# Background weight loads of 128 partitions issued as 120 and 8, in a fused decoder layer

## The chip, the cores and the metric

The kernel runs on one core of a Trainium2 chip, in fp32 throughout. The metric is the device time of one execution in microseconds. The kernel before the change took 1419.83 us, the median of three runs (1419.16 to 1420.77 us).

## The reference

One post-norm hybrid decoder layer for 512 tokens of width 1024:

```python
q, k, v, gu, gv = split(x @ w_in)
attn = rms_norm(stick_breaking_attention(q, k, v))
gm = rms_norm(gmlp_spatial_gating(gelu(gu), gelu(gv)))
x = layer_norm(ALPHA * x + concat(attn, gm) @ w_out)
x = layer_norm(ALPHA * x + peer(x))      # the long part
gate = sigmoid(x @ w_gate + b_gate)
x = layer_norm(ALPHA * x + gate * (p @ w_proj))
```

`peer` retrieves experts by product keys. For each token and each of 8 heads a query (`x @ wq`) is scored against two sets of 128 sub-keys, and 16 of the 16,384 experts are chosen. Each has a row u and a row v of 1024 numbers. The output is the sum over 8 x 16 experts of `gate * gelu(u . x) * v`.

## The kernel before

The tokens are four tiles of 128, one token to a partition. The expert part is cut into 32 units, one for a tile and a head (`UNITS`), of 16 experts each. Unit u, expert c is gather n = 16 u + c: GpSimd issues an indirect DMA at L737 (`gather`) that fetches one row `uv` (u and v side by side, 8 KiB) for each of the 128 tokens, 1 MiB in all. There are 554 such DMAs, as some are torn in two, where the two halves of their place aren't neighbours, and the last ones are cut shorter.

The rows land in a ring of 14, later 16, places of 4 KiB per partition at the front of `arena`, the one large buffer in which nearly everything lives. A gather waits until its places are free (`wait_place`). When it has landed, DVE forms the dot product u . x (L1970), ACT the gelu (L1580, L1583) and the row v scaled by it (L1592), and PE adds the scaled row into PSUM through an identity matrix (L1331). Then the v part of the place is free; the u part is free after the dot product.

Everything else runs in the shadow of this stream, step by step, by tables written out by hand (`HALF_AT`, `Z_AT`, `OUT_AT`, `TAIL_AT`): the projections of the other three tiles, their attention, the output projection, and the tail with `w_gate` and `w_proj`.

SyncE (SP) issues every ordinary load and store, in one order written out by hand. The startup loads come first: x, w_gv, w_k, w_q, w_v, w_gu, then at L624 the first `wq` (weights of one head, 1 MiB, 8 KiB to a partition), the sub-keys, w_out, xT. Behind them come the background loads, each after a wait until its buffer is free:

- `load_wq` (L658) loads the weights of a head into one of seven homes, some of them cut into pieces of 2 or 4 KiB per partition. It is called for units 3, 4, 1, 2, 6 and 5 early on, for 7 and 16 later, and for 23 and 21 in the tail.
- L673 and L675 load the two halves of `w_out` (2 MiB each) for the other three tiles.
- L684 loads `w_gate` (4 MiB, 32 KiB to a partition), L689 the embedding `pT`, L696 the two halves of `w_proj` (512 KiB each).

Each DMA adds 16 to its semaphore when it has landed. PE waits for `wq` in `query` (L999), for `wout_in` in the projection pieces, for `tail_in` in `weight_sums` and for `proj_in` in `embedding_product`. One line carries a count of loads:

```python
pe.wait_ge(wq_in[b], 16 * len(wq_homes[b]) * wq_load(u)[1])
```

Of the kernel before, what the change touches and what calls it, by code (L numbers as in the profile page):

```python
# [15 lines left out]
P = 128  # L16
D = 1024
S = 512
NT = S // P
KD = D // P  # L20
# [17 lines left out]
assert PART_STEP * U_LIFE % PARTS == PARTS - 1  # L38
FIRST_PART = 8
LANDINGS = 8  # L40
GRP = 2
OUT_PIECES = ((0, 512), (512, 832), (832, 1024))
LAST_COLS = (0, 288, 576, 864, D)
# [12 lines left out]
A, G_, H, V, R, L, E = range(7)  # L56
UNITS = ([(0, 0, A), (0, 1, A), (0, 2, A), (0, 3, L), (0, 4, R), (0, 5, E), (0, 6, A), (0, 7, G_)]
         + [(1, 7, G_), (1, 6, A), (1, 5, E), (1, 3, L), (2, 3, L), (2, 5, E), (2, 4, R), (1, 4, R)]
         + [(1, 2, V), (3, 3, L), (3, 5, E), (3, 4, R), (1, 0, H), (1, 1, R), (2, 1, R), (2, 0, H)]
         + [(2, 7, G_), (2, 2, V), (2, 6, A), (3, 2, V), (3, 6, A), (3, 7, G_), (3, 0, H), (3, 1, R)])  # L60
# [154 lines left out]
def wq_load(u):  # L215

    n, held, last, before, fresh = 0, None, None, None, False
    for v in [0] + QUERIES[:Q_NO[u]]:
        if UNITS[v][2] == UNITS[u][2]:
            fresh = UNITS[v][1] != held  # L220
            if fresh:
                n, held, before = n + 1, UNITS[v][1], last
            last = v
    return fresh, n, before
# [29 lines left out]
def build(nc, a, out):  # L254
    ctx = ExitStack()
    with ctx:
# [64 lines left out]
        w_k, w_q, w_v, w_gu = take(4096), take(4096), take(4096), take(4096)  # L321
        w_late = arena[:, at[0] - 8192:at[0]]
        subk = take(PH * 2 * NKEY)
        wq_a = take(KD * QD)
# [6 lines left out]
        wq_l = take(KD * QD)  # L331
# [70 lines left out]
        w_outA = w_v.rearrange("p (c n) -> p c n", c=WB)  # L402
        w_outG = w_gu.rearrange("p (c n) -> p c n", c=WB)
# [175 lines left out]
        def _(sp):  # L579
# [7 lines left out]
            def load_gv(i):  # L587
# [4 lines left out]
                else:  # L592
                    for k in range(k0, k1):
                        sp.dma_start(w_gv[k], a["w_gv"][:, AW * k:AW * (k + 1)].rearrange("p (b n) -> p b n", b=WB))\
                            .then_inc(wgv_in[i], 16)

            def load_part(dst, name, loaded, i):
                part = slice(i * D // len(loaded), (i + 1) * D // len(loaded))
                sp.dma_start(dst.rearrange("p (b n) -> p b n", b=WB)[:, :, part],
                             a[name].rearrange("p (b n) -> p b n", b=WB)[:, :, part]).then_inc(loaded[i], 16)  # L600
# [20 lines left out]
            load_parts(w_gu, "w_gu", wgu_in)  # L621
            sp.dma_start(gA[:, :], a["gA"][:, :]).then_inc(gain_cols_in, 16)
            sp.dma_start(gG[:, :], a["gG"][:, :]).then_inc(gain_cols_in, 16)
            sp.dma_start(wq_a.rearrange("p (k n) -> p k n", k=KD), a["wq"][0]).then_inc(wq_in[A], 16)  # L624
            sp.dma_start(subk[:, 0:2 * NKEY], a["subk"][:, 0:2 * NKEY]).then_inc(subk0_in, 16)
            for i, (c0, c1) in enumerate(WOUT_PARTS):
                sp.dma_start(w_out0[:, c0:c1, :], a["w_out"][:, c0:c1, :]).then_inc(wout0_in[i], 16)
# [8 lines left out]
            def load_wq(u, parts=slice(None)):  # L636
                b = UNITS[u][2]
                fresh, n, before = wq_load(u)
                if not fresh:
                    return  # L640
                if before is not None:
                    sp.wait_ge(q_done, Q_NO[before] + 1 if before else 1)
                elif b == G_ and parts.start is None:
                    sp.wait_ge(gm_ready, NT)
                elif b == G_:
                    sp.wait_ge(piece_done, piece_of(1, 3) + 1)
                elif b == H:
                    sp.wait_ge(run_added, 1)
                    sp.wait_ge(piece_done, piece_of(2, 3) + 1)
                elif b == E:  # L650
                    sp.wait_ge(piece_done, PIECES.index(("q", 3)) + 1)
                elif b == V:
                    sp.wait_ge(slot_free, ASIDE[0] + 1)
                elif b == R:
                    sp.wait_ge(out0_done, 2)
                ends = list(itertools.accumulate(home.shape[-1] for home in wq_homes[b]))
                for home, end in list(zip(wq_homes[b], ends))[parts]:
                    sp.dma_start(home, a["wq"][UNITS[u][1]].rearrange("p k n -> p (k n)")[:, end - home.shape[-1]:end])\  # L658
                        .then_inc(wq_in[b], 16)

            def store(t, i):
                for j in range(2):
# [7 lines left out]
            for u in (4, 1, 2, 6, 5):  # L670
                load_wq(u)
            sp.wait_ge(piece_done, 13)
            sp.dma_start(w_outG, a["w_out"][:, 4:8, :]).then_inc(wout_in[1], 16)  # L673
            sp.wait_ge(piece_done, NP)
            sp.dma_start(w_outA, a["w_out"][:, 0:4, :]).then_inc(wout_in[0], 16)  # L675
            load_wq(7, slice(None, 2))
            load_wq(7, slice(2, None))
            load_wq(16)
# [2 lines left out]
            for p in (piece_of(NT - 1, 7), piece_of(NT - 1, 8)):  # L681
                sp.wait_ge(piece_taken[p % 2], p // 2 + 1)
            sp.dma_start(b_gate[0:1, :], a["ple_bgate"][:, :]).then_inc(gain_in, 16)
            sp.dma_start(w_gate, a["w_gate"][:, :, :]).then_inc(tail_in, 16)  # L684
            sp.wait_ge(q_done, Q_NO[17] + 1)
            for i, name in enumerate(("ln2_g", "ln2_b")):
                sp.dma_start(gain_rows[i * KD:(i + 1) * KD, :], a[name][0, :].rearrange("(k n) -> k n", k=KD))\
                    .then_inc(gain_in, 16)
            sp.dma_start(pT, a["pT"][:, :, :]).then_inc(tail_in, 16)  # L689
            for dst, name in ((ln2_g, "ln2_g"), (ln2_b, "ln2_b")):  # L690
                sp.dma_start(dst[0:1, :], a[name][:, :]).then_inc(ln2_in, 16)
            load_wq(23)
            load_wq(21)
            sp.wait_ge(slot_free, ASIDE[1] + 1)
            for k in range(2):
                sp.dma_start(w_proj[k], a["w_proj"][:, k, :]).then_inc(proj_in, 16)  # L696
            sp.wait_ge(q_done, Q_NO[30] + 1)
            sp.wait_ge(gate_done, 2)
            for dst, name in ((ln3_g, "ln3_g"), (ln3_b, "ln3_b")):
# [96 lines left out]
        def _(pe):  # L796
# [199 lines left out]

            def query(u):
                t, h, b = UNITS[u]
                pe.wait_ge(wq_in[b], 16 * len(wq_homes[b]) * wq_load(u)[1])  # L999
                pe.wait_ge(score_used, EARLY[u][0] + 2 if u in EARLY else u)  # L1000
                if t == 0:
                    pe.wait_ge(x1T_ready, 2)
                else:
                    wait_taken(piece_of(t, 7))
                    wait_taken(piece_of(t, 8))
                if u > 1:
                    pe.wait_ge(qs_ready, Q_NO[u] - 1)
                for half in range(2):
                    for k in range(KD):
                        i = mm(ps[:, 7, half * P:(half + 1) * P], wq[b][k][:, half * P:(half + 1) * P],  # L1010
                               x1T[t][:, k, :], start=(k == 0), stop=(k == KD - 1))
                i.then_inc(q_done, 1)
# [80 lines left out]
            for j in range(2):  # L1093
                pe.wait_ge(pre_ready, j + 1)
                transposes((4, 7)[j], x1_0, j).then_inc(pre_tr, 1)
            pe.wait_ge(wq_in[A], 16)
            pe.wait_ge(pre_cols_ready, 1)
            for j in range(2):
                for half in range(2):
# [49 lines left out]
            def out_piece(t, i):  # L1149

                p = piece_of(t, i)
                bank = piece_bank(p)
                wait_taken(p - 2)
                if i == 0:
                    pe.wait_ge(attn_sq, TILE_LAST[t] + 1)
                    sum_squares(bank, asq, 0)
                    pe.wait_ge(gm_sq, t + 1)
                    sum_squares(bank, gsq[t - 1], 1).then_inc(piece_done, 1)
                elif i in (1, 3):
                    if i == 1:  # L1160
                        pe.wait_ge(gm_kept, t + 1)
                        pe.wait_ge(wout_in[1], 16)
                    project_half(bank, gmT[t], w_outG, i // 2).then_inc(piece_done, 1)
                elif i in (2, 4):
                    if i == 2:
                        pe.wait_ge(attn_kept, TILE_LAST[t] + 1)
                        pe.wait_ge(wout_in[0], 16)
                    project_half(bank, attnT[t], w_outA, i // 2 - 1).then_inc(piece_done, 1)
                elif i in (5, 6):
                    first_norm_rows(bank, 1, i - 5).then_inc(piece_done, 1)  # L1170
                else:
                    block_transposes(bank, x1[t], i - 7).then_inc(piece_done, 1)
# [18 lines left out]
            def weight_sums(j, k0):  # L1191

                if k0 == 0 and j == 0:
                    pe.wait_ge(tail_in, 16 * 2)
                    pe.wait_ge(cols_kept, 1)
                    pe.wait_ge(x_scaled, 2 * NT - 1)
                for k in range(k0, k0 + 2):
                    mm(ps[0:2, 4 + j, :], gcols[:, k, :], w_gate[:, k, j * HALF:(j + 1) * HALF],
                       start=(k == 0), stop=False, skip_group_check=True)
                if k0 == KD - 2:  # L1200
                    mm(ps[0:2, 4 + j, :], iota16[0:1, 0:2], b_gate[0:1, j * HALF:(j + 1) * HALF],
                       start=False, stop=True, skip_group_check=True).then_inc(sums_done, 1)
# [40 lines left out]
            def embedding_product(i, j, bank):  # L1243
                t = TAILS[i]
                if i == 0 and j == 0:
                    pe.wait_ge(proj_in, 16 * 2)
                for k in range(2):
                    m = mm(ps[:, bank, :], pT[:, k, t * P:(t + 1) * P],
                           w_proj[k][:, j * HALF:(j + 1) * HALF], start=(k == 0), stop=(k == 1))
                m.then_inc(embedding_done, 1)  # L1250
# [1030 lines left out]
```

## Time and profile before

| | |
|---|---|
| median of three runs | 1419.83 us |
| the profiled execution, its time | 1420.48 us |
| its span, first to last instruction | 1418.7 us |
| busy: PE, DVE, ACT, POOL | 81%, 76%, 71%, 44% |
| moved by DMA | 582.00 MB, 410 GB/s over the span |

The profile is of one execution. Times in it are microseconds from the start of the span. PE is TensorE, DVE VectorE, ACT ScalarE, POOL GpSimd; SPq is SyncE's queue, which issues DMAs. The DMA share is the mean busy share of the core's sixteen DMA engines. A row such as `arena<-in_wq` names the buffer written and the tensor read.

### The profile page before, as it was taken

The page shows a single profiled execution, that of the slowest core. Times are in us where ns is not written, and L with a number is a line of the kernel's source. Part 1 is how long each engine was busy: PE and PEld are TensorE (multiplying, and loading weights), DVE is VectorE, ACT ScalarE, POOL GpSimd, SP SyncE. Part 2 cuts the span into 40 slices and gives each one's busy share as a digit, 9 for nine tenths or more (in the row PEclk, how much of TensorE's full clock was granted, in tenths as well). Part 3 has the DMA queues.
Part 4 walks back from the last instruction along what each step waited for, and adds up shares of the span by engine and source line. Part 5 has one row for each costly group of instructions (what it writes and reads, how often), then busy time and mean ns, then how long its engine had stood idle before and what let it go on. Part 6 is the DMA issues. An engine that isn't in the chain of part 4 may idle for free.

```text
span 1418.7 us, 19770 instructions
## 1 busy us (share of the span) xinstructions
PE 1143.8 (81%) x6884; PEld 886.1 (62%) x6884; DVE 1080.2 (76%) x2602; ACT 1007.1 (71%) x1770; POOL 623.3 (44%) x570
## 2 busy tenths in 40 slices
PE   9999999998679887787657887887677767876666
PEld 4567787676677777666556466765565546555545
DVE  1488867778778887778766668878888788878867
ACT  2245768679878978877756777778777877778663
POOL 1044444344544554545433444444555454544450
PEclk9999999999889999998867998898768977888788
DMA  9899999999999999999999999999999999999993
GB/s 350 313 377 426 420 426 425 427 425 424 399 427 405 425 422 425 426 426 424 433 421 424 426 425 425 416 426 426 425 427 425 426 425 426 426 426 426 426 421 117
DMA packets 94255, 582.00 MB, mean 410 GB/s; under 512 B 10206, under 2 KB 15750, under 8 KB 31563
## 3 DMA queue, kind: packets, MB, share of 16 engines
q0 software_dynamic: 79328, 536.91, 90.3%
q1 hardware_dynamic: 14826, 43.83, 8.0%
q8 instruction: 54, 0.88, 0.2%
q14 instruction: 47, 0.38, 0.1%
HBM read 578.60 MB, written 2.10 MB: 409 GB/s over the span
## 4 chain that ended last, share of the span: by engine, by line
DMA 44%; PE 25%; DVE 17%; ACT 7%; issue 5%; POOL 2%; SPq 0%; POOLq 0%; DVEq 0%; ACTq 0%
DMA arena<-in_uv,ids 43%; DVE arena L1970 8%; PE ps L1331 8%; ACT arena L1592 3%; PE ps L1144 3%; PE ps L809 2%; PE ps L1010 2%; PE ps L802 2%; POOL arena L737 2%; PE ps L819 1%; PE ps L1221 1%; ACT actv L1583 1%; ACT L1640 1%; ACT L1632 1%; DVE cands L1839 1%
## 5 line engine op out<-in xcount | busy, mean ns | idle before, releaser
L737 POOL DMA_INDIRECT arena<-in_uv,ids x554 | 618.2, 1116 | 729.5 <-DVE hid L1970 364.1
L1331 PE MATMUL ps<-ident,arena 128*128 128x128 f32 x4076 | 615.4, 308 | 255.5 <-ACT arena L1592 252.6
L1331 PEld LDWEIGHTS ps<-ident,arena 128*128 128x128 f32 x4076 | 526.5, 158 | 362.6 <-ACT arena L1592 324.0
L1970 DVE CUSTOM_DVE_ANT_1 arena<-arena 128x1024 f32<-128x1024 f32 x384 | 468.2, 1224 | 184.4 <-DMA arena<-in_uv,ids 181.1
L1592 ACT ACTIVATE arena<-arena,actv 128x1024 f32<-128x1024 f32 x511 | 572.9, 1140 | 10.1
L1580 ACT ACTIVATE gel<-hid 128x1 f32<-128x1 f32 (+1 forms) x410 | 81.3, 198 | 275.0 <-DVE hid L1970 262.9
L1970 DVE CUSTOM_DVE_ANT_0 arena<-arena 128x1024 f32<-128x1024 f32 x128 | 155.3, 1223 | 61.0 <-DMA arena<-in_uv,ids 59.8
L1583 ACT ACTIVATE actv<-gel,gates 128x1 f32<-128x1 f32 x512 | 139.8, 292 | 13.3
L1010 PE MATMUL ps<-arena 128*128 128x128 f32 x992 | 120.5, 281 | 0.0
L1010 PEld LDWEIGHTS ps<-arena 128*128 128x128 f32 x992 | 118.5, 199 | 0.0
L1144 PE MATMUL ps<-arena 128*128 128x384 f32 x192 | 65.9, 486 | 0.0
L1221 PE MATMUL ps<-arena 128*128 128x512 f32 (+2 forms) x160 | 59.0, 516 | 0.0
L1632 ACT ACT_TABLE_LOAD x45 | 57.7, 1283 | 0.8
L1640 ACT ACT_TABLE_LOAD x45 | 57.7, 1283 | 0.8
L1144 PEld LDWEIGHTS ps<-arena 128*128 128x128 f32 x192 | 34.6, 190 | 19.1
L958 PE MATMUL ps<-arena 128*128 128x512 f32 x96 | 45.5, 618 | 0.6 <-DVE arena L1980 0.4
L1970 DVE DVE_READ_ACCUMULATOR2_ANT hid<- 128x1 f32 x512 | 42.3, 83 | 0.0
L1221 PEld LDWEIGHTS ps<-arena 128*128 128x128 f32 x160 | 29.1, 196 | 20.4 <-issue 18.1
L958 PEld LDWEIGHTS ps<-arena 128*128 128x128 f32 x96 | 18.5, 202 | 19.8 <-issue 18.4
L809 PE MATMUL ps<-arena 128*128 128x512 f32 x64 | 29.4, 599 | 1.2 <-ACT arena L1489 0.7
L802 PE MATMUL ps<-arena 128*128 128x512 f32 x64 | 28.9, 594 | 0.0
L1839 DVE TENSOR_TENSOR cands<-cands,topf 128x512 f32<-128x512 f32 x31 | 21.5, 692 | 1.1
(267 smaller groups left out, 1026.7 us busy)
## 6 DMA issues: line engine op xcount, KB each, us to landing
arena<-in_wq SPq DMA_DIRECT2D x9, 1024.0 KB, 9.2
arena<-in_uv,ids POOLq DMA_INDIRECT x554, 10.3
arena<-in_w_out SPq DMA_DIRECT2D x2, 2048.0 KB, 11.9
arena<-in_w_gate SPq DMA_DIRECT2D x1, 4096.0 KB, 17.2
arena<-in_w_out SPq DMA_DIRECT2D x3, 1024.0 KB, 13.1
arena<-in_w_k SPq DMA_DIRECT2D x4, 512.0 KB, 8.3
arena<-in_w_q SPq DMA_DIRECT2D x2, 1024.0 KB, 10.2
arena<-in_w_v SPq DMA_DIRECT2D x2, 1024.0 KB, 10.4
```

Source lines behind the costliest of these rows:

```text
L737: nc.gpsimd.indirect_dma_start(out=dst, out_offset=None, in_=a["uv"][:, :], in_offset=bass.IndirectOffsetOnAxis(ap=ids[:, u % 4, c:c + 1], ...
L958: i = mm(ps[:, bank, :], src[:, c, :], w[:, c, j * HALF:(j + 1) * HALF], start=(c == 0), stop=(c == WB - 1))
L1010: i = mm(ps[:, 7, half * P:(half + 1) * P], wq[b][k][:, half * P:(half + 1) * P], x1T[t][:, k, :], start=(k == 0), stop=(k == KD - 1))
L1144: i = mm(ps[:, piece_bank(p), 0:REST], w[:, b * D + k * P:b * D + (k + 1) * P], xT[:, k, :], start=(k == 0), stop=(k == KD - 1), skip_grou ...
L1221: m = mm(ps[:, bank, place:place + c1 - c0], acc[t][:, k * P:(k + 1) * P], w_gate[:, k, c0:c1], start=(k == 0 and place == 0), stop=(k == ...
L1331: i = mm(ps[:, run_bank(r) + k // 4, (k % 4) * P:(k % 4 + 1) * P], v_row(u, c)[:, k * P:(k + 1) * P], ident[:, :], is_transpose=True, star ...
L1580: fn(gel[:, i, cols], hid[:, i, cols], ACT.Gelu).then_inc(gel_ready, cols.stop - cols.start)
L1583: fn(actv[:, i, c:c + 1], gel[:, i, c:c + 1], ACT.Copy, scale=gates[:, i, c:c + 1])\
L1592: fn(r, r, ACT.Copy, scale=actv[:, i, c:c + 1]).then_inc(scaled, 1)
L1632: act.preload_act_table_set("natural_log_exp_and_others")
L1640: act.preload_act_table_set("gelu_and_others")
L1970: v.tensor_tensor_reduce(out=r, in0=r, in1=x1[t], scale=1.0, scalar=0.0, op0=ALU.mult, op1=ALU.add, accum_out=hid[:, i, c:c + 1]).then_inc ...
```

## The change

Each load of the list above that covers all 128 partitions, from the first `wq` on, goes through a new helper, which issues it as two DMAs: partitions 0 to 119, and partitions 120 to 127. Both add 16 to the same semaphore, so the waits count 32 to a load. The loads ahead of L624, and those of w_out for the first tile, of the sub-keys, of xT and of the gains, stay as they are.

```diff
+MOST = 120
...
+            def load_split(dst, src, loaded):
+
+                for rows in (slice(0, MOST), slice(MOST, P)):
+                    sp.dma_start(dst[rows, :], src[rows, :]).then_inc(loaded, 16)
...
-            sp.dma_start(wq_a.rearrange("p (k n) -> p k n", k=KD), a["wq"][0]).then_inc(wq_in[A], 16)
+            load_split(wq_a, a["wq"][0].rearrange("p k n -> p (k n)"), wq_in[A])
...
-                    sp.dma_start(home, a["wq"][UNITS[u][1]].rearrange("p k n -> p (k n)")[:, end - home.shape[-1]:end])\
-                        .then_inc(wq_in[b], 16)
+                    load_split(home, a["wq"][UNITS[u][1]].rearrange("p k n -> p (k n)")[:, end - home.shape[-1]:end], wq_in[b])
...
-            sp.dma_start(w_outG, a["w_out"][:, 4:8, :]).then_inc(wout_in[1], 16)
+            load_split(w_gu, a["w_out"][:, 4:8, :].rearrange("p c n -> p (c n)"), wout_in[1])
...
-            sp.dma_start(w_outA, a["w_out"][:, 0:4, :]).then_inc(wout_in[0], 16)
+            load_split(w_v, a["w_out"][:, 0:4, :].rearrange("p c n -> p (c n)"), wout_in[0])
...
-            sp.dma_start(w_gate, a["w_gate"][:, :, :]).then_inc(tail_in, 16)
+            load_split(w_late, a["w_gate"][:, :, :].rearrange("p k n -> p (k n)"), tail_in)
...
-            sp.dma_start(pT, a["pT"][:, :, :]).then_inc(tail_in, 16)
+            load_split(wq_l[:, D:2 * D], a["pT"][:, :, :].rearrange("p k s -> p (k s)"), tail_in)
...
-                sp.dma_start(w_proj[k], a["w_proj"][:, k, :]).then_inc(proj_in, 16)
+                load_split(w_proj[k], a["w_proj"][:, k, :], proj_in)
...
-                pe.wait_ge(wq_in[b], 16 * len(wq_homes[b]) * wq_load(u)[1])
+                pe.wait_ge(wq_in[b], 32 * len(wq_homes[b]) * wq_load(u)[1])
```

The other waits for these semaphores (`wq_in[A]`, `wout_in`, `tail_in`, `proj_in`) are doubled in the same way.

## Rows read from the trace of the kernel before

**Rows 1.** The page: the span, and the DMA share in 40 slices.

```profile
span 1418.7 us, 19770 instructions
DMA  9899999999999999999999999999999999999993
```

**Rows 2.** The page, DMA queues: packets, MB, share of 16 engines.

```profile
q0 software_dynamic: 79328, 536.91, 90.3%
q1 hardware_dynamic: 14826, 43.83, 8.0%
```

**Rows 3.** The page: the chain that ended last, by engine and by line.

```profile
DMA 44%; PE 25%; DVE 17%; ACT 7%; issue 5%; POOL 2%; SPq 0%; POOLq 0%; DVEq 0%; ACTq 0%
DMA arena<-in_uv,ids 43%; DVE arena L1970 8%; PE ps L1331 8%; ACT arena L1592 3%; PE ps L1144 3%; PE ps L809 2%; PE ps L1010 2%; PE ps L802 2%; POOL arena L737 2%; PE ps L819 1%; PE ps L1221 1%; ACT actv L1583 1%; ACT L1640 1%; ACT L1632 1%; DVE cands L1839 1%
```

**Rows 4.** Windows: us, busy (x instructions) by engine, PEclk, DMA share, GB/s.

```profile
70.00:80.00 10.00, 10.00 (x30) 4.84 (x31) 8.72 (x38) 2.24 (x5) 3.91 (x4) 1.00 0.73 262
...
90.00:150.00 60.00, 58.39 (x354) 43.81 (x353) 53.67 (x148) 35.41 (x65) 24.64 (x23) 1.00 1.01 423
150.00:360.00 210.00, 197.59 (x1296) 151.71 (x1295) 159.17 (x382) 161.88 (x270) 93.06 (x85) 0.99 1.01 422
360.00:375.00 15.00, 12.67 (x92) 11.86 (x91) 11.91 (x26) 11.07 (x19) 6.82 (x7) 0.88 1.01 409
...
435.00:455.00 20.00, 19.75 (x124) 14.80 (x123) 19.15 (x41) 17.91 (x29) 11.16 (x10) 1.00 0.97 390
...
900.00:920.00 20.00, 18.92 (x124) 14.52 (x123) 17.86 (x39) 16.64 (x32) 8.96 (x9) 1.00 1.00 413
920.00:1350.00 430.00, 313.69 (x1759) 246.32 (x1757) 350.61 (x838) 323.56 (x583) 210.93 (x185) 0.82 1.01 426
...
1380.00:1395.00 15.00, 10.65 (x55) 8.28 (x54) 10.56 (x19) 10.32 (x22) 5.74 (x5) 0.75 0.61 239
```

**Rows 5.** Waits: who waited for whom, us in total, times, longest.

```profile
DVE arena L1970 <- DMA arena<-in_uv,ids: 240.9, 255, 9.3
...
PEld ps L809 <- DMA arena<-in_w_gv: 1.4, 1, 1.4
```

**Rows 6.** DMA issues: count, KB each, median us from issue to landing.

```profile
arena<-in_wq SPq DMA_DIRECT2D x9, 1024.0 KB, 9.2
...
arena<-in_w_out SPq DMA_DIRECT2D x2, 2048.0 KB, 11.9
arena<-in_w_gate SPq DMA_DIRECT2D x1, 4096.0 KB, 17.2
...
arena<-in_wq SPq DMA_DIRECT2D x2, 512.0 KB, 13.8
arena<-in_wq SPq DMA_DIRECT2D x4, 256.0 KB, 15.8
arena<-in_w_proj SPq DMA_DIRECT2D x2, 512.0 KB, 8.8
...
arena<-in_pT SPq DMA_DIRECT2D x1, 512.0 KB, 7.9
...
arena<-in_gmlp_bs SPq DMA_DIRECT2D x2, 128.0 KB, 10.8
...
cands<-in_gmlp_bs SPq DMA_DIRECT2D x1, 4.0 KB
gA<-in_gA SPq DMA_DIRECT2D x1, 2.0 KB, 12.9
```

**Rows 7.** Timeline of SP's queue: start us, us, what it issues.

```profile
29.06 0.57 SPq L624 DMA_DIRECT2D arena<-in_wq  x1
...
49.25 0.88 SPq L658 DMA_DIRECT2D arena<-in_wq  x1
...
64.65 5.39 SPq L658 DMA_DIRECT2D arena<-in_wq  x2
...
92.98 106.06 SPq L658 DMA_DIRECT2D arena<-in_wq  x3
...
746.49 0.29 SPq L687 DMA_DIRECT2D arena<-in_ln_g  x1
```

More of the change, by code:

```diff
@@ L1095, in _ @@
                 transposes((4, 7)[j], x1_0, j).then_inc(pre_tr, 1)
-            pe.wait_ge(wq_in[A], 16)
+            pe.wait_ge(wq_in[A], 32)
             pe.wait_ge(pre_cols_ready, 1)
@@ L1161, in out_piece @@
                         pe.wait_ge(gm_kept, t + 1)
-                        pe.wait_ge(wout_in[1], 16)
+                        pe.wait_ge(wout_in[1], 32)
                     project_half(bank, gmT[t], w_outG, i // 2).then_inc(piece_done, 1)
@@ L1166, in out_piece @@
                         pe.wait_ge(attn_kept, TILE_LAST[t] + 1)
-                        pe.wait_ge(wout_in[0], 16)
+                        pe.wait_ge(wout_in[0], 32)
                     project_half(bank, attnT[t], w_outA, i // 2 - 1).then_inc(piece_done, 1)
@@ L1193, in weight_sums @@
                 if k0 == 0 and j == 0:
-                    pe.wait_ge(tail_in, 16 * 2)
+                    pe.wait_ge(tail_in, 32 * 2)
                     pe.wait_ge(cols_kept, 1)
@@ L1245, in embedding_product @@
                 if i == 0 and j == 0:
-                    pe.wait_ge(proj_in, 16 * 2)
+                    pe.wait_ge(proj_in, 32 * 2)
                 for k in range(2):
```

## The prediction

> **What bounds the kernel now.** I read the busy shares first, then the DMA queues, the chain, the windows, the waits and the DMA issues. The busy line of the slices shows DMA at nine tenths in all but two slices, and the gathers of expert rows (q0) fill 90.3% of the sixteen DMA engines' span, the loads issued by SP (q1) 8.0%, so 98.3% together [rows 1, 2]. The chain that ended last spends 44% in DMA, nearly all of it in gathers, with PE second at 25% [rows 3]. The windows say it more sharply. The mean busy share of all sixteen engines is 1.00 to 1.01 from 90 us to 1350 us, apart from 0.97 in 435:455 (it goes over 1 because packets overlap a little), and 426 GB/s is the full rate, held over 430 us [rows 4]. DVE, which takes each row as it lands, waits 240.9 us in all for gathers [rows 5]. So from 90 us on the kernel is a stream of bytes through sixteen engines that hardly ever rest. The mean of sixteen leaves no room for one engine that works while fifteen idle. Whoever adds work to an engine here adds it to the end, unless it falls into one of the dips: against 426 GB/s, the stretch 150:360 lost (426-422)/426 x 210 = 2.0 us, 360:375 lost 0.6, 435:455 lost 1.7 and 900:920 lost 0.6 [rows 4].
>
> **The change, part by part.** It touches no compute instruction. The split loads are one of 1 MiB at L624, eight of 1 MiB, two of 512 KiB and four of 256 KiB at L658, two of 2 MiB (L673, L675), w_gate of 4 MiB, pT of 512 KiB and two w_proj of 512 KiB [rows 6]. That is 21 loads and 20.5 MiB, which become 42 DMAs. The same bytes move. What moves is their division over the engines.
>
> *Division.* A load of 128 rows gives each of sixteen engines eight rows. The list of issues gives a landing time for every load of 64 or 128 rows, however small (gA has 2 KB), and none for those of 8 rows or of one [rows 6], so a load of 8 rows isn't run by all sixteen as the others are; I take it as one row on each of eight engines. 120 rows aren't sixteen equal shares, but fifteen times eight. Fifteen engines then have their eight rows as before, one has none of the 120, and eight of the sixteen get a ninth row. Per MiB of load a row is 8 KiB. An engine moves 426/16 = 26.6 GB/s [rows 4], so a row of 8 KiB takes 0.308 us.
>
> By the Trainium skill, page DMA: Bandwidth & Descriptors, section Why a DMA increments its semaphore by 16 and not by 1, a load runs on the largest number of engines up to sixteen that divides its rows, the lowest-numbered ones first. By that rule engines 0 to 7 would carry nine rows, 8 to 14 eight and the last none, and the sum would be the one below. No row here shows which engine has which number.
>
> *Loads behind 90 us.* Of the loads, L624 (29.06 us), the one at 49.25 us and the two from 64.65 us, 4 MiB, are issued before 90 us [rows 7]. 16.5 MiB remain, 8 MiB of them before 360 us: three of L658 from 92.98 us [rows 7], both of w_out and the first 1 MiB that follows them. A ninth row of each costs the eight engines 16.5 x 0.308 = **5.08 us**. These engines never rest, so I take it whole. From below, the dips could swallow a part: 0.6 + 1.7 us of the 2.46 us that the first 8 MiB add, and 0.6 us of the rest, which leaves 2.2 us. I take the whole, since a dip in the mean of sixteen is most likely made by engines that ran ahead, not by the last one, and the last one is what a landing waits for.
>
> *Loads before 90 us.* 4 x 0.308 = 1.2 us at most. I cost it at nothing: the DMA rate is down to 262 GB/s from 70 to 80 us, with PE busy 10.00 of 10 us [rows 4], so it is hidden behind PE. If that cover were gone, it would be 1.2 us.
>
> *The relieved engine.* It has 16.5 x 8 x 0.308 = 40.6 us less to do. A gather lands when the last of its sixteen shares has landed, so this buys nothing unless that engine is the last. The engine will run ahead by as many gathers as are queued and then idle.
>
> *Issue.* An 8-row DMA takes SP 0.29 us [rows 7]; 21 of them are 6.1 us. SP is a queue of its own that waits most of the time, and POOL, which issues the gathers, issues none of these. Behind L624 stand the startup loads, each 0.3 us later. In the waits no PE instruction waits for a load of wq, w_out, w_gate, pT or w_proj, and the longest wait of PE for any load is the 1.4 us for w_gv ahead of all this [rows 5]. Cost nothing; without cover 0.3 us.
>
> *Waits.* The counts are doubled and no wait is added. A load lands later by its ninth row and by gathers' packets that alternate with it: 0.6 us for 8 KiB rows, 2.5 us for the 32 KiB rows of w_gate. Landing took 9 to 17 us [rows 6], and the tail that needs w_gate begins far later. Nothing.
>
> *Sum.* The profiled execution took 1420.48 us, and 5.08 us more is 1425.56 us. The median of the runs is 0.65 us lower than that execution, so I predict 1419.83 + 5.08 = **1424.9 us**.
>
> **The rivals.** First, **the last one is relieved**, the case on the other side. If one engine alone sets the pace and is the one left out of the 120 rows, then what the others idle is its lead as a brake: the four dips (4.9 us) and, in 1380:1395, at most (426-239)/426 x 15 = 6.6 us [rows 4], part of which is just that the stream ends there. Of these 11.5 us the eight longer engines take 5.08 back: 1413.4 us at the least, about 1417 us with half of the tail counted. It decides from the point where that engine's lag at the end exceeds 5.1 us. For it: the rate of the last stretch, 239 GB/s at a busy share of 0.61 [rows 4], leaves room for one straggler. Against it: the 1.00 to 1.01 of all before, and that one engine in sixteen must be the right one. Chance 0.08. By the Trainium skill, same page, section Latency and other measured facts, DMA engines 7 and 15 are usually the slower ones; with 15 relieved, 7 would be among those with nine rows, so that by this rule the time would still go up. No row shows engines apart.
>
> Second, **an even division**. If the 120 rows are spread over sixteen engines as eights and sevens, and the eight single rows fall on those with seven, every engine has the same bytes as now, and the time is 1419.8 us, or 1420.2 with the startup issue. For it: nothing in the rows says that 120 must be fifteen eights. Against it: the missing landing times show that row counts change the number of engines. Chance 0.12. The Trainium skill's same page, section Rules for kernel authors, says that two transfers to disjoint parts of the partitions gain nothing over one, as both use all sixteen engines; taken literally it gives this outcome.
>
> Third, **the dips swallow it**: 1419.83 + 2.2 = 1422.0 us, worked out above. For it: the first dips come right behind the 8 MiB, and PE is busy 197.59 of 210 us in 150:360 [rows 4]. Against it: DMA isn't below 1.01 there. Chance 0.12.
>
> **How the numbers follow.** What a measurement of this kernel can tell from no change is about 0.2%, 2.8 us. The forecast has 0.68 and is over that bound. Within it lie the even division and the swallowed case, 0.24 together. Faster is 0.08. The range goes from the even division, 1420.0 us, to 1427.0 us, which is 1419.83 + 5.08 + 1.2 for the startup + 0.3 for the issue + 0.6 for the spread of single executions; it leaves out the relieved case and little above. The forecast's own range is 1423.0 to 1427.0 us.
>
> **What would show it.** In the profile after, the list of issues should have 21 DMAs of 8 rows without a landing time; if those of 120 rows have none either, they don't run on all sixteen. The bytes stay at 582 MB, the mean rate in 150:360, where 6 of the 16.5 MiB are loaded, falls from 422 by some 4 GB/s, and in 920:1350, where nothing is loaded, it stays at 426. The end of the stream of gathers moves by about 5 us, half of it by 360 us. PE's waits for the split loads stay at nothing. The forecast is wrong if the last gather is issued no later than now, or if the delay is there before 90 us. A time under 1419 us would say that the engine left out was the last one; a new PE wait for wq would say that late loads, not the ninth row, cost the time.

## The result and the profile after

The kernel with the change took 1495.98 us, the median of six runs (1491.29 to 1497.14), against 1419.49 us for the kernel before in as many. The ratio is 1.0532 (95% interval 1.0514 to 1.0550), 76.5 us more. The forecast was 1424.9 us: slower, but by 5 us.

The page of the profile after, first the span, the DMA share and the rate in 40 slices, then the queues, and the split loads in the list of issues:

```profile
span 1494.4 us, 19791 instructions
...
DMA  9999999999999999999999999999999999999993
GB/s 331 305 330 378 421 377 423 323 299 410 396 427 424 425 414 424 427 375 411 426 235 385 383 425 374 374 405 426 422 425 426 427 425 426 426 427 425 426 424 148
DMA packets 94401, 582.00 MB, mean 389 GB/s; under 512 B 10352, under 2 KB 15896, under 8 KB 31709
...
q0 software_dynamic: 79328, 536.91, 88.6%
q1 hardware_dynamic: 14973, 43.83, 10.3%
...
arena<-in_wq SPq DMA_DIRECT2D x9, 960.0 KB
arena<-in_w_out SPq DMA_DIRECT2D x2, 1920.0 KB
arena<-in_w_gate SPq DMA_DIRECT2D x1, 3840.0 KB
```

The same 582.00 MB move and the engines are as busy as they were [rows 1, 2], but the rate isn't what it was. It is 426 GB/s where nothing is loaded beside the gathers, and sinks to as little as 235 in the slices with split loads. The loads' queue (q1) holds the engines for 10.3% of 1494.4 us instead of 8.0% of 1418.7 us, with the same bytes: 154 us instead of 113, 40 us more. The gathers' queue (q0) holds them for 1324 us instead of 1281, 43 us more, though not one gather was changed. So about half of the added engine time lies in the gathers.

The windows of the profile after, in the columns of [rows 4]; the first is for the comparison with [rows 4], the others are the stretches with loads and one without:

```profile
150.00:360.00 210.00, 187.24 (x1152) 141.24 (x1151) 137.77 (x329) 133.79 (x227) 77.95 (x74) 0.94 1.01 374
...
85.00:380.00 295.00, 259.70 (x1585) 195.85 (x1584) 203.78 (x501) 186.76 (x319) 113.20 (x104) 0.95 1.01 373
640.00:680.00 40.00, 32.01 (x164) 23.82 (x165) 25.52 (x67) 24.92 (x45) 14.94 (x14) 0.87 1.01 377
745.00:850.00 105.00, 52.87 (x313) 46.38 (x314) 51.69 (x128) 47.55 (x91) 28.43 (x29) 0.64 1.01 329
900.00:970.00 70.00, 48.56 (x270) 38.63 (x269) 48.02 (x107) 42.84 (x81) 26.88 (x26) 0.75 1.01 371
...
1040.00:1440.00 400.00, 283.00 (x1559) 223.48 (x1558) 326.32 (x780) 301.39 (x542) 197.66 (x172) 0.81 1.01 425
```

The stretches of the kernel before in which the same loads run:

```profile
80.00:340.00 260.00, 253.23 (x1580) 189.47 (x1579) 203.74 (x505) 185.09 (x318) 114.48 (x104) 1.00 1.01 423
600.00:640.00 40.00, 35.78 (x193) 25.54 (x194) 30.37 (x78) 27.47 (x50) 17.31 (x15) 0.91 1.01 425
700.00:780.00 80.00, 50.17 (x315) 43.78 (x314) 50.31 (x124) 47.99 (x90) 27.43 (x28) 0.72 1.01 426
830.00:880.00 50.00, 40.06 (x259) 33.05 (x257) 37.28 (x79) 36.62 (x70) 22.14 (x20) 0.86 1.01 426
```

Against 426 GB/s the four stretches with loads lost 36.7, 4.6, 23.9 and 9.0 us, 74.2 us together, where before they lost 1.9 us. The difference of 72.3 us and a start of the gathers that is 3.2 us later (below) make 75.5 us, and the span grew by 75.7 us. The 400 us without loads ran at 425 GB/s, within 1 us of the full rate. The share stays at 1.01: an engine counts as busy for longer with each packet. The trace keeps every packet's duration. A packet of 8 KiB of a load took 309 ns before and 525 ns after (medians, in 80:340 and 85:380), one of a gather 311 and 339 ns on average. The gathers' own instruction tells of the delay in two lines, before and after (duration, then first and last start):

```profile
L737 POOL DMA_INDIRECT arena<-in_uv,ids x554: 932/938/1990, 74.0 to 1385.4; - x185
```

```profile
L742 POOL DMA_INDIRECT arena<-in_uv,ids x554: 932/937/1980, 77.2 to 1462.7; - x185
```

The stream begins 3.2 us later and its last gather is issued 77.3 us later. DVE's wait for gathers grew from 240.9 us [rows 5], and one wait of DVE for a startup load is new:

```profile
DVE arena L1975 <- DMA arena<-in_uv,ids: 309.6, 259, 20.1
...
DVE arena L1727 <- DMA arena<-in_ln_b: 3.5, 1, 3.5
```

No PE instruction waits for a split load.

### The profile page after: what moved, and what is told of

Read it like the earlier page. It is cut to its first block, busy times and chain, and to the rows that moved or that the text cites. A ratio compares the mean times of both kernels' runs of the same rounds, so it can differ in the third digit from the quotient of the medians.

```text
span 1494.4 us, 19791 instructions
## 1 busy us (share of the span) xinstructions
PE 1167.2 (78%) x6884; PEld 909.5 (61%) x6884; DVE 1079.7 (72%) x2602; ACT 1008.0 (67%) x1770; POOL 617.3 (41%) x570
## 2 busy tenths in 40 slices
DMA packets 94401, 582.00 MB, mean 389 GB/s; under 512 B 10352, under 2 KB 15896, under 8 KB 31709
## 3 DMA queue, kind: packets, MB, share of 16 engines
q1 hardware_dynamic: 14973, 43.83, 10.3%
## 4 chain that ended last, share of the span: by engine, by line
DMA 48%; PE 19%; DVE 16%; ACT 6%; issue 6%; SPq 4%; POOL 2%; POOLq 0%; DVEq 0%; ACTq 0%
DMA arena<-in_uv,ids 46%; PE ps L1336 8%; DVE arena L1975 8%; ACT arena L1597 3%; PE ps L1015 3%; PE ps L1149 2%; POOL arena L742 2%; PE ps L1226 1%; DMA arena<-in_ln_b 1%; ACT actv L1588 1%; PE ps L1203 1%; SPq L636 1%; PE ps L807 1%; SPq L585 1%; ACT L1637 1%
## 5 line engine op out<-in xcount | busy, mean ns | idle before, releaser
L1336 PE MATMUL ps<-ident,arena 128*128 128x128 f32 x4076 | 634.8, 315 | 301.6 <-ACT arena L1597 291.2
L1336 PEld LDWEIGHTS ps<-ident,arena 128*128 128x128 f32 x4076 | 545.5, 163 | 409.0 <-ACT arena L1597 360.5
L1585 ACT ACTIVATE gel<-hid 128x1 f32<-128x1 f32 (+1 forms) x410 | 81.3, 198 | 355.5 <-DVE hid L1975 329.7
L1015 PE MATMUL ps<-arena 128*128 128x128 f32 x992 | 125.1, 288 | 0.0
L1015 PEld LDWEIGHTS ps<-arena 128*128 128x128 f32 x992 | 123.3, 206 | 0.0
L1149 PEld LDWEIGHTS ps<-arena 128*128 128x128 f32 x192 | 35.3, 194 | 19.7 <-issue 1.2
L1226 PEld LDWEIGHTS ps<-arena 128*128 128x128 f32 x160 | 29.1, 195 | 20.9 <-issue 18.7
L963 PEld LDWEIGHTS ps<-arena 128*128 128x128 f32 x96 | 17.6, 193 | 18.7 <-issue 17.2
L1027 PE MATMUL ps<-arena,qs 128*128 128x128 f32 x96 | 16.1, 291 | 9.6 <-ACT qs L1466 9.6
## 6 DMA issues: line engine op xcount, KB each, us to landing
arena<-in_w_out SPq DMA_DIRECT2D x3, 1024.0 KB, 17.3
```

What stands on the lines that cost most here:

```text
L963: i = mm(ps[:, bank, :], src[:, c, :], w[:, c, j * HALF:(j + 1) * HALF], start=(c == 0), stop=(c == WB - 1))
L1149: i = mm(ps[:, piece_bank(p), 0:REST], w[:, b * D + k * P:b * D + (k + 1) * P], xT[:, k, :], start=(k == 0), stop=(k == KD - 1), skip_grou ...
L1226: m = mm(ps[:, bank, place:place + c1 - c0], acc[t][:, k * P:(k + 1) * P], w_gate[:, k, c0:c1], start=(k == 0 and place == 0), stop=(k == ...
L1336: i = mm(ps[:, run_bank(r) + k // 4, (k % 4) * P:(k % 4 + 1) * P], v_row(u, c)[:, k * P:(k + 1) * P], ident[:, :], is_transpose=True, star ...
L1585: fn(gel[:, i, cols], hid[:, i, cols], ACT.Gelu).then_inc(gel_ready, cols.stop - cols.start)
```

## The experiments

**Theories.** Theory P (place): with 120 rows, the engines no longer each write to a part of SBUF of their own. Several write to the same part at once, packets take about twice as long, and the gathers' packets between them are held up too. The Trainium skill, page SBUF — State Buffer, section Door 1: The DMA port swizzle, maps groups of four partitions to sixteen ports, partitions 32 apart to the same one, and a copy's bandwidth goes with the ports that its partitions reach; 128 rows divide over sixteen engines so that each has one port. No run here names an engine or a port. Theory F (fifteen): a load that isn't run by all sixteen engines is slow, or it is the memory side that suffers. Theory T (two): two DMAs on one queue cost. Later a fourth was tested, that loads which land late hold up a query on PE. The runs named m1, m2 and m3 compute nothing of the layer and are one execution each; the others are medians of 4 to 10 executions, against 13 or 14 of the kernel before.

**Two DMAs cut by columns** (e1_columns).

```diff
-                for rows in (slice(0, MOST), slice(MOST, P)):
-                    sp.dma_start(dst[rows, :], src[rows, :]).then_inc(loaded, 16)
+                n = dst.shape[-1]
+                for cols in (slice(0, n * MOST // P), slice(n * MOST // P, n)):
+                    sp.dma_start(dst[:, cols], src[:, cols]).then_inc(loaded, 16)
```

> The same 21 loads are issued as two DMAs each, but cut by columns: 128 partitions with 15/16 of each row, then 128 partitions with the last 1/16. Theory P (place): a load of 120 partitions makes engines write into the same part of SBUF at the same time, so that their packets take twice as long, the gathers' packets too; here every engine keeps the partitions it had, so the time is within 3 us of before (1417 to 1423 us). Theory F (fifteen): a load that runs on fewer than sixteen engines is slow by itself, or on the memory side; here also within 3 us of before. Theory T (two DMAs): it is the pair of DMAs on one queue that costs; here about 1495 us, as with the change.

1421.63 us against 1420.48 us before, ratio 1.0002 (0.9991 to 1.0013). A second DMA for each load costs nothing that can be measured. Theory T is out.

**112 and 16 partitions** (e2_112_16), `MOST = 112` in place of 120.

> The change with 112 and 16 partitions in place of 120 and 8; both numbers divide by sixteen, so all engines have the same bytes as before (7 rows and 1 row). Theory P: engine and partitions no longer match, so packets still take longer: 1450 to 1500 us. Theory F: all sixteen engines are used, so 1417 to 1424 us. Theory T: about 1495 us.

1471.33 us, ratio 1.0359 (1.0326 to 1.0391), 51 us more. Both numbers divide by sixteen, q1 has 15162 packets, 336 = 21 x 16 more than before, so both halves ran on sixteen engines, and the loads are still slow. This speaks against F.

**64 and 64 partitions** (e3_64_64), `MOST = 64`.

> The change with 64 and 64 partitions; each half gives every engine four rows. Theory P: each half reaches only half of the places that 128 partitions reach, so a load takes twice as long: 1450 to 1500 us. Theory F: 1417 to 1424 us. Theory T: about 1495 us.

1478.61 us, ratio 1.0413 (1.0387 to 1.0440), 58 us more. The most even split of rows that there is costs three quarters of what 120 and 8 cost.

**The forms by themselves** (m1_forms). The kernel's body is ten times these lines, with other slices:

```python
for h in range(N):        # N = 6
    sp.dma_start(dst(h, slice(0, 120)), src(h, slice(0, 120))).then_inc(sems[1], 16)
sp.wait_ge(sems[1], 16 * N)
```

> No layer at all: this kernel computes nothing of the reference and writes zeros. It issues six loads of 8 KiB rows back to back, waits for all, and goes on to the next form, with nothing else on the DMA engines. Forms in order: 128 rows; rows 0 to 119; rows 8 to 127; 112; 96; 64; 16 rows into partitions 0 to 15; the same 16 rows into partitions 0, 8, ..., 120; the same into 0, 4, ..., 60; 8 rows. At 26.6 GB/s an engine moves a row in 0.308 us, so six loads of 128 rows take 14.8 us and about 2 us for the wait. Theory P: 120 rows take about 28 us instead of the 14.8 us of eight rows an engine, 64 rows also about 15 us instead of 7.4, 16 rows into neighbouring partitions about 7 us and into partitions 8 apart about 4 us, with the same rows read. Theory F: 120 rows are slow, and the forms on sixteen engines take their bytes' time: 112 rows 12.9 us, 96 rows 11.1 us, 64 rows 7.4 us, both forms of 16 rows 1.8 us, each and about 2 us for the wait. Theory T: every form takes its bytes' time, 120 rows too.

The timeline of SP's queue; each row is one form, and its time runs to the next row's start:

```profile
0.73 3.12 SPq L34 DMA_DIRECT2D big<-in_wq  x6
18.05 2.98 SPq L37 DMA_DIRECT2D big<-in_wq  x6
48.22 3.00 SPq L40 DMA_DIRECT2D big<-in_wq  x6
78.16 3.16 SPq L43 DMA_DIRECT2D big<-in_wq  x6
99.84 3.35 SPq L46 DMA_DIRECT2D big<-in_wq  x6
122.54 3.74 SPq L49 DMA_DIRECT2D big<-in_wq  x6
140.06 2.63 SPq L52 DMA_DIRECT2D big<-in_wq  x6
148.72 3.67 SPq L55 DMA_DIRECT2D big<-in_wq  x6
154.37 3.66 SPq L58 DMA_DIRECT2D big<-in_wq  x6
160.11 1.97 SPq L61 DMA_DIRECT2D big<-in_wq  x6
168.59 2.91 SPq L65 DMA_DIRECT2D out<-zero  x4
```

The packets of 4 bytes count the engines: the six loads of a form have 96 of them, sixteen a load, for 128, 112, 96, 64 and 16 rows, 90 for 120 rows (fifteen a load) and 48 for 8 rows (eight a load).

Six loads of 128 rows took 17.3 us, of rows 0 to 119 30.2 us and of rows 8 to 127 29.9 us, of 112 rows 21.7 us, of 96 22.7 us, of 64 17.5 us: fewer bytes for more time, and half the bytes for the same time. The pair that decides is L52 and L55. The same sixteen rows are read, into partitions 0 to 15 in 8.7 us and into partitions 0, 8, ..., 120 in 5.7 us. Only the place differs. The packets say the same more sharply: one of 8 KiB took 309 ns (median) with 128 rows, 606 with 120, 464 with 112, 554 with 96 and 639 with 64, and 1202 ns for the sixteen neighbours against 418 for the sixteen spread ones. The windows (us, busy of DVE and POOL, PEclk, DMA share, GB/s) inside the forms of 128, 120, 112 and 64 rows:

```profile
2.00:15.00 13.00, 0.00 (x0) 0.00 (x0) 1.00 0.97 406
20.00:45.00 25.00, 0.00 (x0) 0.00 (x0) 1.00 0.96 215
...
80.00:96.00 16.00, 0.00 (x0) 0.00 (x0) 1.00 1.02 288
...
125.00:137.00 12.00, 0.00 (x0) 0.00 (x0) 1.00 1.02 209
```

With 120 rows the engines move half the rate of 128 at nearly the same busy share. The share is 0.96 where 112 and 64 rows show 1.02; 15/16 of 1.02 is 0.96, one engine of sixteen at rest. The Trainium skill's port rule (the page and section named above) has partitions 0 to 63 reach half of the ports. In its plainest case the trace agrees: 64 partitions take as long as 128.

The sign that the forecast had set for the number of engines, a missing landing time, isn't one. By themselves the loads of 120 rows have a landing time:

```profile
big<-in_wq SPq DMA_DIRECT2D x12, 960.0 KB, 17.4
```

And w_out cut by columns, all 128 partitions, has none in e1_columns. The count of packets decides.

**Memory to memory, and other places** (m2_memory). The same frame; the first five forms write to a tensor in memory.

> Computes nothing of the reference and writes zeros. Six copies of 8 KiB rows back to back of each form, first from memory to memory (128, 120, 112, 64, 16 rows), then into SBUF: 32 rows into partitions 0 to 31; the same into 0, 4, ..., 124; 16 rows into 0, 8, ..., 120; 8 rows into 0, 4, ..., 28; the same into 0 to 7. Theory P: the place in SBUF is what collides, so from memory to memory the time goes with the rows of the busiest engine: 120 as long as 128, 112 seven eighths, 64 half, 16 an eighth. 8 rows into partitions 4 apart about 2 us and into neighbours about 5 us. Theory F: 120 rows are as slow from memory to memory as into SBUF, nearly twice the time of 128.

```profile
0.73 3.91 SPq L34 DMA_DIRECT2D scratch<-in_wq  x6
22.09 5.11 SPq L37 DMA_DIRECT2D scratch<-in_wq  x6
42.47 3.78 SPq L40 DMA_DIRECT2D scratch<-in_wq  x6
61.00 3.69 SPq L43 DMA_DIRECT2D scratch<-in_wq  x6
73.08 3.65 SPq L46 DMA_DIRECT2D scratch<-in_wq  x6
78.54 2.69 SPq L49 DMA_DIRECT2D big<-in_wq  x6
88.05 3.72 SPq L52 DMA_DIRECT2D big<-in_wq  x6
95.77 3.69 SPq L55 DMA_DIRECT2D big<-in_wq  x6
101.62 4.05 SPq L58 DMA_DIRECT2D big<-in_wq  x6
107.48 1.97 SPq L61 DMA_DIRECT2D big<-in_wq  x6
116.15 2.91 SPq L65 DMA_DIRECT2D out<-zero  x4
```

From memory to memory 128 rows took 21.4 us, 120 rows 20.4, 112 rows 18.5 and 64 rows 12.1: less for less. The reading side and the number of engines are cleared, and theory F falls. A second pair confirms the place: the same 32 rows, on sixteen engines both times, took 9.5 us into partitions 0 to 31 (L49) and 7.7 us into partitions 0, 4, ..., 124 (L52), at 640 and 309 ns a packet. Sixteen rows took 5.5 us where an eighth was expected, since SP needs 3.65 us only to issue six DMAs. The same floor spoils the 8 rows four apart: 5.9 us, 4.05 of them issue, where 2 were expected. Eight neighbours still took 8.7 us.

**Only w_gate split** (e4_gate_only), on the kernel of before.

```diff
-            sp.dma_start(w_gate, a["w_gate"][:, :, :]).then_inc(tail_in, 16)
+            for rows in (slice(0, 120), slice(120, P)):
+                sp.dma_start(w_late[rows, :], a["w_gate"][rows, :, :].rearrange("p k n -> p (k n)")).then_inc(tail_in, 16)
...
-                    pe.wait_ge(tail_in, 16 * 2)
+                    pe.wait_ge(tail_in, 16 * 3)
```

> The kernel of before with one load split, that of w_gate (4 of the 20.5 MiB). Theory P: the cost goes with the bytes that are loaded in this form, 4/20.5 to 4/16.5 of the 76 us of the change: 15 to 19 us more, about 1437 us. Rival (late waits): the 76 us come mostly from queries that wait for a late wq, and w_gate, which nobody waits for soon, costs about its ninth row alone, 1.2 us: about 1421 us.

1438.95 us against 1419.88, ratio 1.0129 (1.0113 to 1.0146), 19 us more for 4 MiB that nobody waits for soon. In the window around it

```profile
700.00:745.00 45.00, 13.82 (x78) 11.36 (x76) 12.84 (x35) 13.54 (x27) 7.10 (x8) 0.57 0.99 269
```

the stream lost 45 x (426-269)/426 = 16.6 us. The cost goes with the bytes, not with a query that waits.

**The ninth row by itself** (e5_ninth_row_8, e6_row_on_16). The loads are whole, and the waits count 16 again.

```diff
+                sp.dma_start(dst, src).then_inc(loaded, 16)
+                sp.dma_start(a["scratch"][slice(MOST, P), at_col[0]:at_col[0] + n], src[slice(MOST, P), :]).then_inc(out_done, 16)
```

The second run copies `slice(P - 16, P)` instead.

> The prediction's own term by itself. All loads are whole as before; behind each, its last 8 rows are copied once more, from memory to a scratch in memory, so eight of the engines get a ninth row and nothing more is written into SBUF. If the ninth row is worth what the prediction said, and one of the eight engines is the last of the sixteen: 5 us more (1424 to 1426 us). If the last engine is one of the other eight: 0 to 3 us more. Theory P has no collisions here, so nowhere near 1495 us.

> As the ninth-row run, but 16 rows are copied, one more for each of the sixteen engines: 5 us more whichever engine is the last. If the eight-row run shows as much, the last engine is one of its eight; if that shows clearly less, it is not.

The eight rows gave 1424.74 us against 1419.88, ratio 1.0036 (1.0024 to 1.0049), which is 5.1 us (3.4 to 7.0). The sixteen rows gave 1424.98 us, ratio 1.0037 (1.0022 to 1.0052), 5.2 us (3.1 to 7.4). The prediction's own term was 5.08 us. Within these intervals eight engines cost as much as sixteen, so no engine outside the eight was behind them by more than 4 us (7.4 - 3.4). The rival in which the relieved engine is the last one needed a lag of over 5.1 us. That these eight are the engines that get a ninth row in the change is taken over from the prediction; no run tells engines apart.

**The forms beside a stream** (m3_beside_stream). POOL issues sixteen whole loads, SP six of a form beside them:

```python
for i in range(16):
    nc.gpsimd.dma_start(big[:, 2048 * i:2048 * (i + 1)], src(i % 8, slice(0, P))).then_inc(streamed, 16)
```

> Computes nothing of the reference and writes zeros. Seven segments; in each, POOL issues a stream of sixteen loads of 128 rows of 8 KiB, as the gathers' queue does, and SP issues six loads beside it: none; six of 128 rows; six of 120 and 8; six of 120 alone; six of 8 alone; six of 112 and 16; six of 64 and 64. At 426 GB/s the stream alone takes 39.4 us and with six whole loads 54.2 us, each and some 3 us for issue and waits. Theory P, with the price of the layer kernel (76 us for 16.5 MiB, 4.6 us a MiB): 120 and 8 take 54 + 28 = 82 us, more than the 15 to 17 us that the same forms cost over whole loads with nothing beside them, since the stream's own packets are held up too. 120 alone some 65 to 75 us, 8 alone some 45 to 50 us; 112 and 16 and 64 and 64 between whole loads and 120 and 8. Rival (stream untouched): the stream's packets aren't held up, the extra time is that of the forms alone, 120 and 8 about 54 + 17 = 71 us.

The timeline, the first row of each segment; its time runs to the next one's start:

```profile
1.25 8.45 POOL L36 DMA_DIRECT2D big<-in_wq  x16 [0.80 <-PEq L12]
43.85 3.26 SPq L65 DMA_DIRECT2D side<-in_wq  x6
...
100.96 0.41 SPq L69 DMA_DIRECT2D side<-in_wq  x1
...
182.30 2.99 SPq L74 DMA_DIRECT2D side<-in_wq  x6
...
257.43 1.96 SPq L78 DMA_DIRECT2D side<-in_wq  x6
...
307.27 0.32 SPq L82 DMA_DIRECT2D side<-in_wq  x1
...
383.61 0.52 SPq L87 DMA_DIRECT2D side<-in_wq  x1
...
467.44 2.92 SPq L93 DMA_DIRECT2D out<-zero  x4
```

The stream alone took 42.6 us and with six whole loads 57.1 us. With 120 and 8 it took 81.3 us (82 were expected), with 120 alone 75.1, with 8 alone 49.8, with 112 and 16 76.3 and with 64 and 64 83.8. So 120 and 8 cost 24.2/6 = 4.0 us a MiB over a whole load. Most of it is the 120: (75.1-57.1)/6 = 3.0 us a MiB, where the same form with nothing beside it cost (30.2-17.3)/6 = 2.1 us. The stream's own packets show why it is more: one of 8 KiB took 313 ns on average beside whole loads, 388 ns beside 120 rows and 420 ns beside 120 and 8. The 8 rows cost (49.8-42.6)/6 = 1.2 us a MiB where the prediction had 0.31. For the 16.5 MiB behind 90 us, 4.0 us a MiB is 67 us, and for all 20.5 MiB 83 us; the kernel lost 76.5 us. One thing came out otherwise: 64 and 64 are the dearest here and were expected below 120 and 8, as they are in the layer kernel.

## Why the prediction was wrong

Its first part holds. The kernel is a stream of bytes through engines that never rest, and what lengthens an engine's work lengthens the kernel: a ninth row that lands in memory and not in SBUF is 5.1 us (3.4 to 7.0) for a predicted 5.08. So does the division, by the count of packets: fifteen engines and eight. The landing times from which it was argued don't carry it. The issue on SP and the second DMA cost nothing, as costed, and no PE wait appeared. The 582 MB stayed, and the last 400 us stayed at 425 GB/s.

The step that failed is the price of a row under **Division**: "An engine moves 426/16 = 26.6 GB/s, so a row of 8 KiB takes 0.308 us", used for every row wherever it lands. That rate was read from loads and gathers of 128 partitions, and it belongs to that form. At 120 partitions a row of 8 KiB takes 606 ns by itself and 525 ns in the kernel, the engines together move 215 GB/s instead of 406, and the gathers that share them are held up as well. The term of the sum was 5.08 us. In its place the change took 76.5 us. By the packets it isn't the ninth row that costs most: the eight rows that each engine had before take longer too. The bounds around the term were too narrow for the same reason: both were multiples of 0.308 us a row. The nearest rows that could have warned were the small loads, whose time the trace of before doesn't separate from the gathers beside them.

The startup was costed at nothing, 1.2 us without its cover. The first gather came 3.2 us later, with a new wait of 3.5 us of DVE for ln1_b. The forecast had named a delay before 90 us as a sign against itself, and it appeared. Four of the split loads stand there, so it is likely the same cause, but this wasn't tested: with the cut by columns the first gather also came 1.4 us later, at 75.4 us.

Of the rivals, the even division isn't what 120 and 8 get. Where the division is even, with 112 and 16 or 64 and 64, the kernel takes 51 and 58 us more and not nothing: that rival had the same wrong price. The Trainium skill's rule quoted there is about two transfers to disjoint halves of the partitions. The trace agrees that they don't gain, but 64 and 64 also lose 58 us. No engine was far enough behind for the first rival, and for the dips nothing speaks: the ninth row cost 5.1 us, and even the lower end, 3.4 us, is above the 2.2 us that they would leave. The mean rate in 150:360 was to fall by 4 GB/s; it fell from 422 to 374.

What is shown and what is argued: that the place in SBUF decides is shown by the two forms of sixteen rows, the two of 32 rows and the copies from memory to memory. That the gathers are held up too is shown by their packets. Which partitions each of the fifteen engines takes, and that the ports of the Trainium skill's map (the page and section named above) are where they meet, was not seen by itself; the forms only fit it.

## What to carry to other kernels

A price per byte or per row of a DMA belongs to the set of partitions it was read from. Where DMA is the bound, load all 128 partitions in one DMA and cut along the columns if a cut is needed. That was free here (ratio 1.0002), while the three cuts along the partitions cost 3.6 to 5.3%. The busy share did not tell a collision from work: look at the rate at the same share, or at how long one packet takes.

## What the runs showed of the hardware

- Six loads of 64 partitions took 17.5 us, as long as six of 128 (17.3 us). 96 partitions (22.7 us) and 120 (30.2 us) took longer than 128.
- A packet of 8 KiB took, as a median, 309 ns in loads of 128 rows, 606 in loads of 120 and 1202 in loads of sixteen neighbours. From memory to memory the one of 120 rows took 309 ns.
- A load of 128, 112, 96, 64 or 16 rows ran on sixteen engines, one of 120 on fifteen and one of 8 on eight.
- Sixteen rows into neighbouring partitions took 8.7 us, and the same rows into partitions eight apart 5.7 us.
- A slow load slows the other queue: beside a stream, a load of 120 rows cost 3.0 us over a whole load, by itself 2.1 us, and the stream's packets of 8 KiB took 388 ns on average instead of 313.
- One more row a MiB on eight engines cost 5.1 us (3.4 to 7.0), and on all sixteen 5.2 us (3.1 to 7.4). Within these intervals it didn't matter whether the other eight engines had a row more.
